# One inference step of a two-layer hybrid decoder: memory attention moved forward, output weights loaded in slices, one layer's weight remainders on GpSimd, and filler products in the routing

## The chip, the cores and the metric

The kernel runs on one core of one Trainium2 chip. The metric is the device time of one execution in microseconds (us). The kernel is written by hand for the five engines: TensorE (PE in the profile; PEld is its weight load), VectorE (DVE), ScalarE (ACT), GpSimd (POOL) and SyncE (SP), which here only issues DMA transfers. Each engine works through its own list of instructions in order, and the engines wait for each other by semaphores that only count up.

## The reference, cut to what matters

There are 512 prompt tokens and 8 x 4 sample tokens, all fp32, of width 1024. Each of two layers computes a token mixer (retention in layer 0, forgetting attention over shared keys in layer 1) and beside it attention over 256 memory tokens; both go through one output projection `w_o`, then a norm, then a two-level mixture of 32 experts, then a norm.

```python
for l in range(DEPTH):
    tok = retention(...)  # layer 0: then head_norm and a gate
    # layer 1: tok = forgetting_attention(...)
    mem_out = memory_attention(mq, mem_k[l], mem_v[l])       # softmax(q k) v, 4 heads of 64
    mixed = jnp.concatenate([tok, mem_out], axis=-1) @ w_o[l]
    x = layer_norm(DEEPNORM_ALPHA * x + mixed, ln1_g[l], ln1_b[l])
    ffn = hierarchical_moe(x, w_group[l], b_group[l], w_route[l], b_route[l], w_up[l], w_down[l])
    x = layer_norm(DEEPNORM_ALPHA * x + ffn, ln2_g[l], ln2_b[l])
```

The prompt's memory keys and values are computed from `mem_prompt`; those of the sample groups come from a cache, 256 KB of keys and 256 KB of values for each of the 8 groups and each layer.

## The kernel before, in words

Tokens are handled in five tiles: four of 128 prompt tokens (`i` = 0 to 3) and one of the 32 sample tokens (`i` = 4). The large projections are computed in a split form: an operand is rounded to a shorter form of fp32, the remainder (operand minus its rounded form) is kept beside it, and `split_product` (L828) adds up three products: rounded by rounded (L832), rounded by remainder (L833), remainder by rounded (L834). For the output weights ScalarE rounds (`round_weights`, L1678) and VectorE subtracts (`weights_remainder`, L2169), in eight pieces `k` of 128 rows of `w_o` each; the mixed columns are treated likewise tile by tile (`mix_rounded` L1683, `mix_remainder` L2174).

The stage around the change runs in this order, once for each layer:

1. Token mixer. In layer 0 the sample heads' states are updated (VectorE L2503), then the sample rows are normed and gated, and TensorE turns the gated rows tile by tile (L1352) and ScalarE copies them to `MX` (L1927). In layer 1 TensorE multiplies the page values in four groups (`fs_pv`, L1601 and L1606), VectorE picks out each head's part (L2600 to L2605), and the result's rows are turned (L1614) and copied (L2052).
2. `mem_attention`: for each prompt tile, logits on TensorE (L898), a maximum on VectorE (`top`, L2097), exponentials on ScalarE (`weights`, L1719), scaling by the reciprocal sum on VectorE (`scale`, L2111), a turn on TensorE (L914), copies of the turned weights on ScalarE (L1736) and VectorE (L2105), products with the values (L926), a copy of the result (L1739). In between, the eight cached key blocks of the sample groups are turned (`keys`, L936), copied (L1725), and the samples' logits are computed (`sample_logits`, L944).
3. `project_and_route`: two half tiles of 512 columns for each of the five tiles (`project_tile`), 24 products each. The first half tile waits for the weights' remainders one by one. Between the half tiles come the sample part of memory attention, the turns of normed rows (`cols_of`, L826) and the router's products (`router_tile`, L996). VectorE follows with the residual (L2200), the norm (L2182 to L2190) and the routing (`route_tile`, `choose`, `to_slots`), which ends in a table of slots.
4. `experts`: 16 pairs of experts. GpSimd gathers the rows of a pair by indirect DMA (L667), TensorE turns them (L1073) and multiplies (L1092 and L1112), and GpSimd scatters the result (L671).

SP's queue sets the order of the loads. In `mem_keys` it issues the eight key blocks of a layer, in `output_weights` the two column halves of `w_o` and the router's weights, in `mem_values` the cached values, in `experts` the expert weights. The first expert weights go into the buffer that holds the rounded output weights, so they wait for the last half tile of the projection:

```python
sp.wait_ge(S("wo_mm"), 10 * (l + 1))
up_weights(l, 0, 0)
```

TensorE has a function that issues products whose result nobody reads (`keep_clock`, L811: 128 by 512 columns of plain fp32), used before the change at the expert stage's end and between stages.

Of the kernel before, what the change touches and what calls it, by code (L numbers as in the profile page):

```python
# [19 lines left out]
ALU = mybir.AluOpType  # L20
# [3 lines left out]
P = 128  # L24
# [104 lines left out]
def build(nc, x_prompt, x_sample, mem_prompt, state_ret, cache_fox_k, cache_fox_v, cache_fox_logf, cache_mem_k,  # L129
# [12 lines left out]
    with ctx:  # L142
# [293 lines left out]
        def _(sp):  # L436
# [19 lines left out]
            def output_weights(l):  # L456

                sp.wait_ge(S("fm_mm"), 2 if l == 0 else 10)
                if l:
                    sp.wait_ge(S("fs_pv"), DB // 2)  # L460
                else:
                    sp.wait_ge(S("rr"), 2 * ST + RH)
                for half in range(2):
                    sp.dma_start(wo_v[:, :, 512 * half:512 * half + 512], cols(w_o[l], 512 * half, 512 * half + 512)) \
                        .then_inc(S("wo_in"), 16)
# [8 lines left out]

            def mem_keys(l):

                if l == 0:
                    sp.wait_ge(S("st_out"), 16 * RH)
                else:
                    sp.wait_ge(S("fs_pv"), DB // 2)  # L480
                    sp.wait_ge(S("tk_cp"), 2 * NT + FH // 2)
                for b in range(DB):
                    sp.dma_start(mkc[:, b], cache_mem_k[l, b].rearrange("(t p) h d -> p t (h d)", p=P)) \
                        .then_inc(S("mk_in"), 16)
# [126 lines left out]
            mem_keys(0)  # L611
            output_weights(0)
# [38 lines left out]
            mem_keys(1)  # L651
            output_weights(1)
# [12 lines left out]
        def _(pool):  # L665
# [113 lines left out]
            def by_row(a, *shape):  # L779
# [13 lines left out]
                .then_inc(S("qbd"), 1)  # L793
            dispatch(1)
# [9 lines left out]
        def _(pe):  # L804
# [97 lines left out]
            def mem_attention(l):  # L902
# [45 lines left out]
                for i in range(ST):  # L948
                    turn(i)
                    if i + 2 < ST:  # L950
                        mem_logits(l, i + 2)
                    if i == 0:
                        pe.wait_ge(S("mk_in"), 16 * DB * (l + 1))
                        pe.wait_ge(S("qmb"), l + 1)
                    keys(2 * i)
                    if i == ST - 1:
                        sample_logits(0)
                        sample_logits(1)
                    values(i)
                    keys(2 * i + 1)  # L960
                sample_logits(2)
                sample_logits(3)
# [37 lines left out]
            def project_tile(l, i, halves=(0, 1)):  # L1000
# [3 lines left out]
                for half in halves:  # L1004
# [21 lines left out]
            def project_and_route(l):  # L1026
# [22 lines left out]
                mm(ranks[:, 2:3], C("ones"), cnt[:, 0:1], start=False, stop=True).then_inc(S("rank_mm"), 1)  # L1049
                router_tile(l, NT - 2)  # L1050
# [12 lines left out]
                slots_of(l, 3, NT).then_inc(S("slot_mm"), 1)  # L1063
                pe.wait_ge(S("places"), 4 * l + 3)
# [273 lines left out]
            mem_logits(0, 0)  # L1338
            pe.wait_ge(S("rst"), 2 * ST + RH)
            for i in range(NT):  # L1340
                n = ROWS[i]
                if i == ST:
                    pe.wait_ge(S("rcp"), 2 * ST + RH)
# [1295 lines left out]
```

## Time and profile before

| | |
|---|---|
| runs | 1388.87, 1391.94, 1394.74 us (median 1391.94) |
| the profiled execution | 1388.74 us, its span 1387.1 us |
| TensorE / VectorE / ScalarE / GpSimd busy | 86% / 34% / 27% / 8% of the span |
| DMA | 318.99 MB, 230 GB/s over the span |
| mean granted TensorE clock | 0.932 of full |

The span runs from the first to the last instruction of one profiled execution. A row of a timeline gives an instruction's start and length, the engine, its line in the kernel, its operation, what it writes and reads, and in brackets the idle time of the engine ahead of it and what ended it. The chain of waits is followed back from the last instruction to what released each step. A TensorE product of plain fp32 stands as two rows, one of the split form as one.

### The profile page before, as it was taken

Reading aid. Unit: us, or ns where it says so; the run is one execution under the profiler, and the core shown is the slowest. Engines: PE = TensorE matmul, PEld = TensorE weight load, DVE = VectorE, ACT = ScalarE, POOL = GpSimd, SP = SyncE. Lnnn points to the kernel's source line nnn. Section 1 sums busy time; section 2 is a strip of 40 time slices with the busy share of each in tenths; the row PEclk is TensorE's granted clock in tenths of the full one; section 3 lists DMA queues with packets and bytes.
Section 4 is the critical chain, followed back from the end, with each engine's and each line's share of the span. In section 5 each row is a group of like instructions: output and inputs, shape, how many; then the busy total and the mean of one; then the engine's idle time right before and its main releaser. Section 6 shows DMA issues by size and latency. Waiting matters only on the chain.

```text
span 1387.1 us, 17592 instructions
## 1 busy us (share of the span) xinstructions
PE 1186.0 (86%) x7027; PEld 781.1 (56%) x7027; DVE 472.2 (34%) x1000; ACT 377.8 (27%) x781; POOL 115.4 (8%) x138
## 2 busy tenths in 40 slices
PE   7999998789799777788999988898899799787784
PEld 6999987567634222234879975573576443232231
DVE  3662118565710000003822119535566400000015
ACT  4122325631022111112232317621621122111114
POOL 0000013000011111100200020000000111111100
PEclk9999999899689999999999978987999699999996
DMA  8222323801899999977221406153403999999943
GB/s 326 73 81 92 106 62 108 272 16 47 335 398 424 425 425 426 425 330 271 69 92 61 160 28 216 55 175 129 119 31 152 424 419 424 425 425 426 426 181 119
DMA packets 102882, 318.99 MB, mean 230 GB/s; under 512 B 23166, under 2 KB 56078, under 8 KB 78490
## 3 DMA queue, kind: packets, MB, share of 16 engines
q1 hardware_dynamic: 89866, 287.63, 53.1%
q0 software_dynamic: 12944, 30.36, 5.7%
q8 instruction: 50, 0.82, 0.2%
q14 instruction: 22, 0.18, 0.0%
HBM read 302.23 MB, written 31.44 MB: 241 GB/s over the span
## 4 chain that ended last, share of the span: by engine, by line
PE 53%; DMA 27%; DVE 12%; ACT 3%; issue 2%; SPq 1%; POOLq 0%; DVEq 0%; ACTq 0%
DMA weight_ring<-in_w_up_dram 21%; PE ps L832 9%; PE ps L834 8%; PE ps L833 8%; PE ps L1092 7%; PE ps L1112 2%; DMA work<-stream_rows,ints 2%; DVE work L2559 2%; DVE small L2565 1%; DVE weight_ring_r L2169 1%; DMA weight_ring<-in_w_kv_shared_dram 1%; PE ps L996 1%; SPq L497 1%; PE ps L853 1%; PE ps L1606 1%
## 5 line engine op out<-in xcount | busy, mean ns | idle before, releaser
L2359 DVE TENSOR_TENSOR work<-ps,work 128x256 f32<-128x256 f32 x32 | 13.6, 425 | 427.2 <-ACT work L1788 427.2
L1092 PE MATMUL ps<-expert_weights,work 128*64 128x512 f32 x480 | 123.7, 634 | 33.9 <-DMA expert_weights<-in_w_up_dram 31.5
L1092 PE MATMUL ps<-weight_ring,work 128*64 128x512 f32 x512 | 117.2, 602 | 31.7 <-DMA weight_ring<-in_w_up_dram 31.7
L834 PE MATMUL ps<-mix_cols_r,weight_ring_r 128*128 128x272 f32 x352 | 103.4, 294 | 0.0
L1092 PEld LDWEIGHTS ps<-weight_ring,work 128*64 128x64 f32 x512 | 39.8, 138 | 107.8 <-issue 79.1
L1092 PEld LDWEIGHTS ps<-expert_weights,work 128*64 128x64 f32 x480 | 37.8, 145 | 108.6 <-issue 59.8
L833 PE MATMUL ps<-weight_ring_r,mix_cols_r 128*128 128x384 f32 x256 | 86.9, 339 | 0.0
L1788 ACT ACTIVATE work<-ps 128x256 f32<-128x256 f32 x32 | 12.3, 384 | 261.0 <-PE ps L1092 261.0
L1798 ACT ACTIVATE work<-ps,small 128x512 f32<-128x512 f32 x64 | 40.5, 684 | 124.6 <-PE ps L1112 121.1
L832 PE MATMUL ps<-expert_weights_r 128*128 128x512 f32 (+1 forms) x160 | 66.5, 415 | 6.3 <-DVE weight_ring_r L2169 6.1
L834 PEld LDWEIGHTS ps<-mix_cols_r,weight_ring_r 128*128 128x128 f32 x352 | 67.9, 193 | 0.0
L1112 PE MATMUL ps<-expert_weights,work 128*64 128x512 f32 x240 | 58.4, 597 | 9.8 <-DVE work L2361 6.7
L1112 PE MATMUL ps<-mix_cols,work 128*64 128x512 f32 x256 | 58.5, 597 | 9.7 <-DVE work L2361 6.7
L832 PE MATMUL ps<-mix_cols_r,weight_ring_r 128*128 128x272 f32 x208 | 63.7, 306 | 1.8 <-DVE weight_ring_r L2163 1.8
L833 PE MATMUL ps<-weight_ring_r,expert_weights_r 128*128 128x512 f32 (+1 forms) x160 | 63.5, 397 | 0.0
L834 PE MATMUL ps<-expert_weights_r,mix_cols_r 128*128 128x512 f32 (+1 forms) x160 | 63.4, 396 | 0.0
L833 PE MATMUL ps<-x_cols_r,weight_ring_r 128*128 128x272 f32 x208 | 61.6, 296 | 0.0
L667 POOL DMA_INDIRECT work<-stream_rows,ints x32 | 34.0, 1063 | 274.0 <-PE ps L1073 250.1
L2163 DVE TENSOR_TENSOR weight_ring_r<-weight_ring,weight_ring_r 128x1536 fp32r<-128x1536 f32 (+1 forms) x18 | 28.7, 1636 | 63.9 <-ACT weight_ring_r L1674 34.8
L1073 PEld LDWEIGHTS ps<-const,work 128*128 128x128 f32 x256 | 32.2, 196 | 31.9 <-issue 29.5
L671 POOL DMA_INDIRECT expert_rows<-work,ints x32 | 32.1, 1004 | 206.0 <-ACT work L1798 200.6
L833 PEld LDWEIGHTS ps<-weight_ring_r,mix_cols_r 128*128 128x128 f32 x256 | 48.7, 190 | 0.0
(472 smaller groups left out, 2264.3 us busy)
## 6 DMA issues: line engine op xcount, KB each, us to landing
weight_ring<-in_w_up_dram SPq DMA_DIRECT2D x64, 1024.0 KB, 18.7
expert_weights<-in_w_up_dram SPq DMA_DIRECT2D x56, 1024.0 KB, 18.2
mix_cols<-in_w_down_dram SPq DMA_DIRECT2D x32, 1024.0 KB, 21.6
expert_weights<-in_w_down_dram SPq DMA_DIRECT2D x30, 1024.0 KB, 20.6
weight_ring<-in_w_in_a_dram SPq DMA_DIRECT2D x8, 1536.0 KB, 6.6
weight_ring<-in_w_o_dram SPq DMA_DIRECT2D x4, 2048.0 KB, 12.6
weight_ring<-in_w_kv_shared_dram SPq DMA_DIRECT2D x4, 1536.0 KB, 9.1
expert_weights<-expert_rows SPq DMA_DIRECT2D x6, 1024.0 KB, 9.3
```

What stands on the lines that cost most here:

```text
L497: sp.dma_start(WU[b][:, k], w_up[l].rearrange("g e (p k) f -> p (g e) k f", p=P) [:, bass.ds(pair * 2 + b % 2, 1), k].rearrange("p a k f - ...
L667: pool.indirect_dma_start(xg, None, xs[l], bass.IndirectOffsetOnAxis(tokens, 0), bounds_check=TOK - 1, oob_is_err=False).then_inc(landed, 16)
L671: pool.indirect_dma_start(ys, bass.IndirectOffsetOnAxis(rows, 0), yb, None, bounds_check=2 * TOK - 1, oob_is_err=False).then_inc(landed, 16)
L832: mm(o, a_r, b_r, start=(k == 0), stop=False)
L833: mm(o, a_r, b_lo, start=False, stop=False)
L834: return mm(o, a_lo, b_r, start=False, stop=(k == KD - 1))
L1073: last = tr(bank(2 + half, P * k, P * k + P), xg_k[:, :, kk], ident)
L1092: last = mm(bank(0, rows=(t.start, t.stop)), xgT[:, k, t], up[j][:, k, :], start=(k == 0), stop=(k == KD - 1))
L1112: last = mm(bank(4 + half, rows=(t.start, t.stop)), hid_cols[:, f, t], down[j][:, f, 512 * half:512 * half + 512], start=(f == 0), stop=(f ...
L1798: last = af(yb[:, 512 * half:512 * half + 512], bank(4 + half), ACT.Copy, scale=wslot[:, i:i + 1])
L2163: v.tensor_tensor(w_lo(m)[:, k, :], w_raw(m)[:, k, :], w_r(m)[:, k, :], ALU.subtract) \
L2559: last = v.scalar_tensor_tensor(rows[:, i, 0:w], bank(b, o, o + w), cq[:, i, h:h + 1], fnb[:, h % 2, 0:w], ALU.add, ALU.add)
```

## The change

It has five parts. (1) In `mem_attention` the first two tiles' logits, maxima and, where the order allows, exponentials and scaling are placed ahead of or among the last steps of the token mixer; the samples' rows (layer 0) and the pages' rows (layer 1) are turned inside memory attention, after the first tile's values. (2) The output weights are loaded in slices of `k` and in layer 1 rounded ahead of memory attention's copies; in layer 0 two of eight roundings go into it. (3) In layer 1 the remainders are computed on GpSimd. (4) In the projection the half tile (2, 0) is placed ahead of the turns of tile 0, and the rest follows. (5) `keep_clock` products are added at four places of the routing and the start of the experts. ScalarE also runs two exponentials of one column whose result is not used.

```diff
             def keys_and_output_weights(l):          # SP
+                if l == 0:
+                    sp.wait_ge(S("rr"), 2 * ST + RH)
+                    mem_keys(0, 4, DB)
+                    output_slices(0, 0, 3)
+                    output_slices(0, 4, 6)
+                    sp.wait_ge(S("st_out"), 16 * RH)
+                    mem_keys(0, 0, 4)
+                    output_slices(0, 3, 4)
+                    output_slices(0, 6, KD)
+                else:
+                    sp.wait_ge(S("tk_cp"), 2 * NT + FH // 2)
+                    mem_keys(1, 0, 6)
+                    for q in range(3):
+                        sp.wait_ge(S("fs_pv"), q + 1)
+                        sp.wait_ge(S("wo_in"), 64 + 16 * q)
+                        output_slices(1, 3 * q, min(3 * q + 3, KD))
                     sp.wait_ge(S("fs_pv"), DB // 2)
+                    mem_keys(1, 6, DB)
...
+            for k in range(KD):                      # GpSimd, ahead of dispatch(1)
+                pool.wait_ge(S("wo_r"), KD + k + 1)
+                nc.gpsimd.tensor_tensor(wo_lo[:, k, :], wo_v[:, k, :], wo_r[:, k, :], ALU.subtract).then_inc(S("pool_q"), 1)
             dispatch(1)
...
             def mem_attention(l, last_rows, last_rows_done):   # TensorE
+                turn(0)
+                mem_logits(l, 2)
+                values(0)
+                last_rows()
+                turn(1)
+                mem_logits(l, 3)
+                last_rows_done()
+                pe.sem_inc(S("tok_done"), 1)
+                pe.wait_ge(S("mk_in"), 16 * DB * (l + 1))
+                pe.wait_ge(S("qmb"), l + 1)
+                keys(0)
+                values(1)
...
             def project_tile(l, i, halves=(0, 1)):
-                        if j == 10 * l:
-                            pe.wait_ge(S("wo_lo"), KD * l + k + 1)
+                        if j == 0:
+                            pe.wait_ge(S("wo_lo"), k + 1)
+                        elif j == 10:
+                            pe.wait_ge(S("pool_q"), 8 + k)
...
                 project_tile(l, 1, (1,))             # project_and_route
+                project_tile(l, 2, (0,))
                 cols_of(2 * l + 1, 0)
-                for i in range(2, NT):
+                project_tile(l, 2, (1,))
+                router_tile(l, 0)
+                cols_of(2 * l + 1, 1)
+                for i in range(3, NT):
...
+                pe.wait_ge(S("wo_ev"), 10 * l + 8)
+                keep_clock(7 - 2 * l, 4)
                 router_tile(l, NT - 2)
...
                 slots_of(l, 3, NT).then_inc(S("slot_mm"), 1)
+                pe.wait_ge(S("wo_ev"), 10 * l + 10)
+                keep_clock(5 + 2 * l, 3)
                 pe.wait_ge(S("places"), 4 * l + 3)
...
+                keep_clock(5 + 2 * l, 6)             # experts
                 pe.wait_ge(S("slots"), 3 * l + 1)
                 pe.wait_ge(S("xg_in"), 16 * (s + 1))
                 turn_rows().then_inc(S("xg_free"), 1)
+                keep_clock(5 + 2 * l, 2)
...
                 last.then_inc(S("fs_pv"), 1)         # page values of layer 1
+                if q == 0:
+                    pe.wait_ge(S("fs_c"), 2)
+                    pe.wait_ge(S("fs_c2"), 2)
+                    mem_logits(1, 0)
+                    mem_logits(1, 1)
...
+                weights(0)                           # ScalarE, mem_prompt
+                if l == 0:
+                    gated_columns(2)
+                    gated_columns(3)
+                weights(1)
+                if l:
+                    for q in range(3):
+                        act.wait_ge(S("wo_in"), 64 + 16 * (q + 1))
+                        round_weights(3 * q, min(3 * q + 3, KD))
                 for i in range(ST):
                     act.wait_ge(S("mp_t"), 2 * (n0 + i) + 1)
...
+                    if i == 0 and l == 0:
+                        act.wait_ge(S("head_sd"), 4)
+                        af(hrs[:, ST * RH:], hmv[:, ST * RH:, 1], ACT.Sqrt, bias=eps_hn[:, 0:1]).then_inc(S("head_sd"), 1)
+                        af(row_sq[:, 0:1], eps_ln, ACT.Exp)
...
+                    if i == 3:
+                        keys(4)
+                        round_some(0, 1)
+                        keys(5)
+                        round_some(1, 2)
...
+            mem_top(0, 0)                            # VectorE, layer 0
+            mem_top(0, 1)
             norm_and_gate(ST, NS, range(RH), 2 * ST + RH).then_inc(S("head_sd"), 1)
+            mem_scale(0, 0)
             mem_queries(0)
...
                 dve.wait_ge(S("fs_n"), q + 1)        # VectorE, layer 1, page group q
+                if q < 2:
+                    mem_top(1, q)
+                if q == 1:
+                    mem_scale(1, 0)
```

## Rows read from the trace of the kernel before

**Rows 1.** Windows of the expert stage, layer 0 (us, busy us of engines, clock, DMA share, GB/s).
```profile
390.00:395.00 5.00, 4.50 (x26) 2.00 (x22) 0.85 (x2) 1.21 (x3) 0.09 (x1) 1.00 0.88 297
...
440.00:580.00 140.00, 107.70 (x506) 41.73 (x502) 7.64 (x18) 23.56 (x44) 17.16 (x17) 1.00 1.01 426
```

**Rows 2.** SP's queue: the first expert weights of each layer (start, us, line).
```profile
352.37 2.00 SPq L497 DMA_DIRECT2D expert_weights<-in_w_up_dram  x4
...
1063.43 2.04 SPq L497 DMA_DIRECT2D expert_weights<-in_w_up_dram  x4
```

**Rows 3.** Chain of waits, layer 0, attention to projection (start us, us, what).
```profile
249.17 1.28 ACT L1719
...
261.22 0.09 ACT work L1719
...
277.06 4.63 DVE weight_ring_r L2169 x4
...
287.08 0.50 PE ps L832
```

**Rows 4.** Timeline of TensorE: the turns of tile 0 in both layers.
```profile
309.42 1.19 PE L826 MATMUL ps<-const,x_rows 128*128 128x128 f32 x8 [2.09 <-DVE x_rows L2190]
...
1022.16 1.09 PE L826 MATMUL ps<-const,x_rows 128*128 128x128 f32 x8 [2.08 <-DVE x_rows L2190]
```

**Rows 5.** Chain of waits, layer 0, products behind that idle time.
```profile
313.17 0.43 PE ps L832
...
314.16 0.23 PE ps L832
```

**Rows 6.** Timeline of VectorE, layer 0, end of retention and first maxima.
```profile
241.24 1.22 DVE L2503 SCALAR_TENSOR_TENSOR x_cols<-x_cols,ps 128x1024 f32<-128x1024 f32 x1 [0.84 <-PE ps L1323]
...
244.19 1.65 DVE L2473 SCALAR_TENSOR_TENSOR work<-work,small 32x128 f32<-32x128 f32 x6
...
249.42 1.22 DVE L2097 TENSOR_REDUCE small<-ps 128x4 f32<-128x1024 f32 x1
...
252.64 1.22 DVE L2111 TENSOR_TENSOR work<-work,small 128x1024 f32<-128x1024 f32 x1
```

**Rows 7.** Timeline of ScalarE, layer 0, copies of the gated columns.
```profile
243.43 1.51 ACT L1927 ACTIVATE mix_cols<-ps 128x768 f32<-128x768 f32 x2 [1.58 <-PE ps L1352]
```

**Rows 8.** Timeline of TensorE and ScalarE, layer 1, memory attention.
```profile
956.75 2.00 PE L898 MATMUL ps<-mem_kt,mix_cols 64*128 64x256 f32 x16
...
966.09 1.97 PE L914 MATMUL ps<-const,work 128*128 128x128 f32 x8 [5.78 <-DVE work L2111]
...
988.71 7.68 ACT L1678 ACTIVATE expert_weights_r<-weight_ring 128x1024 fp32r<-128x1024 f32 x8
```

**Rows 9.** Chain of waits, layer 1: third exponentials; end of the first half tile.
```profile
973.96 1.94 ACT work L1719 x8
...
1000.78 0.44 PE ps L969 x4
```

**Rows 10.** Timeline of GpSimd and VectorE, layer 0: two instructions at one time.
```profile
203.59 3.47 POOL L734 TENSOR_TENSOR weight_ring<-expert_weights,const 128x1536 f32<-128x1536 f32 x1 [3.95 <-ACT weight_ring L1888]
...
204.54 0.56 DVE L2459 TENSOR_TENSOR expert_weights<-ps,const 128x384 f32<-128x384 f32 x1 [6.14 <-PE ps L1242]
```

**Rows 11.** Page, DMA issues: count, KB each, median us from issue to landing.
```profile
weight_ring<-in_w_in_a_dram SPq DMA_DIRECT2D x8, 1536.0 KB, 6.6
weight_ring<-in_w_o_dram SPq DMA_DIRECT2D x4, 2048.0 KB, 12.6
```

**Rows 12.** Chain of waits, layer 0: gather, two pairs' products, filler products.
```profile
371.33 8.63 DMA work<-stream_rows,ints
...
383.21 9.83 PE ps L1092 x32
...
398.76 6.87 PE ps L1092 x32
...
625.07 2.58 PE ps L811 x6
```

More of the change, by code:

```diff
@@ L473, in output_weights @@
                     .then_inc(s, 16)
[L475 to L484, printed above, removed]
             def mem_values(l):
@@ L946, in sample_logits @@
                     last.then_inc(S("ms_l"), 1)
[L948 to L960, printed above, removed]
+                turn(0)
[10 more added lines that the diff above has]
+                values(1)
+                keys(1)
+                turn(2)
+                keys(2)
+                values(2)
+                keys(3)
+                turn(3)
+                keys(4)
+                sample_logits(0)
+                keys(5)
+                sample_logits(1)
+                values(3)
+                keys(6)
                 sample_logits(2)
+                keys(7)
                 sample_logits(3)
@@ L1338, in _ @@
             mem_logits(0, 0)
+            pe.wait_ge(S("rcp"), 2 * ST + RH)
+            mem_logits(0, 1)
             pe.wait_ge(S("rst"), 2 * ST + RH)
[L1340 to L1343, printed above, removed]
-                    mem_logits(0, 1)
-                    pe.wait_ge(S("head_sd"), 6)
-                else:
-                    pe.wait_ge(S("gated"), i + 1)
+            for i in range(ST):
+                pe.wait_ge(S("gated"), i + 1)
                 if i >= 2:
@@ L1350, in _, with sample_rows_turned, sample_rows_copied @@
                 for h in range(RH):
-                    o = 2048 + 1024 * (i % 2) + n * h
-                    last = tr(ps[:, o:o + n], R[0:n, i, P * h:P * h + P], ident[0:n, 0:n])
+                    o = 2048 + 1024 * (i % 2) + P * h
+                    last = tr(ps[:, o:o + P], R[:, i, P * h:P * h + P], ident)
                 last.then_inc(S("tk_mm"), 1)
-            pe.wait_ge(S("tk_cp"), NT)
-            pe.sem_inc(S("tok_done"), 1)
-            mem_attention(0)
+            pe.wait_ge(S("tk_cp"), ST)
+            def sample_rows_turned():
+                pe.wait_ge(S("head_sd"), 6)
+                for h in range(RH):
+                    last = tr(bank(7, NS * h, NS * h + NS), R[0:NS, ST, P * h:P * h + P], ident[0:NS, 0:NS])
+                last.then_inc(S("tk_mm"), 1)
+            def sample_rows_copied():
+                pe.wait_ge(S("tk_cp"), NT)
+            mem_attention(0, sample_rows_turned, sample_rows_copied)
             project_and_route(0)
@@ L1919, in _ @@
             sample_row_out(RH - 1)
-            for i in range(NT):
-                n = ROWS[i]
-                if i == ST:
-                    act.wait_ge(S("head_sd"), 4)
-                    af(hrs[:, ST * RH:], hmv[:, ST * RH:, 1], ACT.Sqrt, bias=eps_hn[:, 0:1]).then_inc(S("head_sd"), 1)
-                act.wait_ge(S("tk_mm"), i + 1)
-                o = 2048 + 1024 * (i % 2)
-                af(MX[:, 0:6, P * i:P * i + n], ps[:, o:o + 6 * n].rearrange("p (h n) -> p h n", h=6), ACT.Copy) \
-                    .then_inc(S("tk_cp"), 1)
+            af(row_sq[:, 0:1], eps_ln, ACT.Exp)
+            gated_columns(0)
+            gated_columns(1)
             mem_prompt(0)
@@ L2046, in _ @@
                 rows_turned(q).then_inc(S("fs_c"), 1)
-            act.wait_ge(S("fs_step"), 3)
-            for q in range(GR):
-                for r in range(2):
-                    rr = (64 * r, 64 * r + 64)
-                    src = bank(4, P * q, P * q + P, rows=rr).rearrange("p (b a c) -> p a b c", b=2, a=8)
-                    last = af(MX[rr[0]:rr[1], 0:6, SEQ + 2 * DS * q:SEQ + 2 * DS * q + 2 * DS]
-                              .rearrange("p a (b t) -> p a b t", t=DS), src[:, 0:6, :, DS * r:DS * r + DS], ACT.Copy)
-            last.then_inc(S("fs_step"), 1)
             mem_prompt(1)
@@ L2131, in mem_sample @@
                 v.tensor_scalar(nmx[:, 0:2], mx[:, 0:2], -1.0, None, ALU.mult).then_inc(S("ms_step"), 1)
-                weights_remainder(l, 4, KD)
+                if l == 0:
+                    weights_remainder(0, 4, KD)
                 dve.wait_ge(S("ms_step"), 8 * l + 2)
```

146 lines of the change are left out of this document (89 added, 57 removed).

## The prediction

> **What bounds the kernel now.** I read the windows of the expert stage first, then SP's issues, then the chain of waits through the stage between attention and routing, once per layer. In the expert stage the DMA engines are full: 426 GB/s over 140 us, with one gap, 297 GB/s in the five us when the first pair is late [rows 1]. TensorE waits for weights there. So the stage's length is fixed by bytes, and only its start can move. SP issues its first transfer at 352.37 us in layer 0 and 1063.43 us in layer 1 [rows 2], each the moment the last product of the output projection (wo_mm 10, then 20) frees the buffers. The reader should take from this that a microsecond saved before that last product is a microsecond of the span, while one saved between it and the first expert pair counts only as far as it closes the gap.
>
> Three things can be seen ahead of that product. In layer 0 memory attention starts late: ScalarE loads its Exp table at 249.17 and its third set of exponentials begins at 261.22. Then the first tile's products wait for the weights' remainders, which VectorE only starts at 277.06; the eighth of them releases its product at 287.08 [rows 3]. In layer 1 it is the same: eight roundings in a row from 988.71 [rows 8], and the first half tile ends at 1000.78 [rows 9]. Third, in both layers TensorE stands idle for 2.09 and 2.08 us ahead of the transposes of token tile 0 [rows 4]; in layer 0 the granted clock falls behind that idle time and products that take 0.23 us each take 0.43 [rows 5].
>
> **Layer 0, attention and remainders.** In the new order VectorE's first maximum follows its last state update, which ends at 241.24 + 1.22 = 242.46 [rows 6]. A maximum is 1.22 + about 0.2, so the two are ready at 244.0 and 245.4. ScalarE meanwhile loads the table (1.28, now beside this) and copies gated tiles 0 and 1 (1.51 for two [rows 7]) until about 246.05; four exponentials (1.94 with their reads [rows 9]) end at 248.0. VectorE does the sample rows' norm in between (from 242.46 to 245.84 before, 3.4 us [rows 6]), so to 248.75, then scales (0.18 + 1.22) to 250.2, fills the queries (1.1) to 251.3, copies, scales tile 1 to 254.4, gates the sample rows (1.2) to 255.6 and takes the third maximum to 257.0. The third exponentials start there: 4.2 us before 261.22. The change adds two more table loads (Sqrt, then Exp again) and two dummy activations on ScalarE, 2 x 1.28 + 2 x 0.3 = 3.2 us. They lie between 252 and 255.1, under VectorE's chain; without that cover they cost up to 3.2. From the third exponentials to the end of the sample logits the order of ScalarE's work takes 16 us before (261.22 to 277.06 [rows 3]); two roundings (0.96 each, 7.68 / 8 [rows 8]) join it, so it ends near 274.6. But VectorE has two of eight remainders done by then. From the third, at 275.0: two of 1.16 (4.63 / 4 [rows 3]), the sample maximum 0.85, four of 1.16, to 282.8 and the eighth product there instead of at 287.08: 4.3 us. Bounds: 1 (the maximum that opens the chain waits for late key caches, whose first four now queue behind 2.5 MB of weights) to 5.5 (the roundings fit wholly into ScalarE's waits). I take 4.3.
>
> **Layer 0 and 1, products moved ahead of tile 0's transposes.** Half a tile of projection, 24 x 0.23 = 5.5 us, now stands where the idle time was; tile 0's rows arrive at the time they did, 2.1 us into it. Layer 0 gets back 2.09 + 0.3 on the transposes + 8 x 0.20 of slow products = 4.0; layer 1 gets 2.08 + 0.2 = 2.3 (no slow products follow there). What is late next is tile 1's norm, due some 4 us before its transposes are reached. Bounds 2.1 to 4.0 and 0 to 2.3.
>
> **Layer 1, attention and remainders.** The logits of tiles 0 and 1 (2.00 us [rows 8]) move in front of the second page group, so the last page product ends at 959.0 instead of 956.9, and TensorE's queue behind it waits 2.1. In exchange maxima, exponentials and the first scaling are done among the groups. The first transposes run near 960 (before: 966.09 [rows 8]). ScalarE now has all eight roundings (7.7 [rows 8]) ahead of its first copy of the turned weights: 956.1 to 963.8, so that copy ends at 964.4. The copies of the page rows (1.7), formerly ahead of everything, follow, and the third exponentials start near 968 to 969.5, against 973.96 [rows 9]. From there the old order takes 16 us to the last sample logit: 984 to 985.5. Nothing is left to round, so 24 products run in 5.5 us and end near 990.3: 10.5 us before 1000.78. I take off 1.0, since TensorE is idle for 2 us near 963 and may then work at 0.43 for a stretch, as it did behind the idle time in layer 0 [rows 5]; 9.5 is left.
>
> This stands on two things. The weights arrive in three slices, each issued only when the one before it has landed and a page group is done. A transfer of 1536 KB lands in 6.6 us [rows 11]: 949.9, 956.5, and 961.5 for the smaller third. ScalarE needs the third at 961.8, so there is no slack: 9 us each would cost 6. And the remainders are GpSimd's, behind its last copy and ahead of the second layer's row transfers, which come 40 us later. No row shows this size there. Nearest are 3.47 us for 1536 columns [rows 10], 2.26 ns per column, so 2.3 us; VectorE's 1.22 for 1024 [rows 6] is the bound below, and 2.3 + 1.22, if each is kept waiting by one VectorE instruction, above. Eight take 18.5 from 957, to 975.5, or 28 to 985: either way done before the product that needs them.
>
> The nearest pair of rows shows no hindrance: VectorE's 0.56 us inside the 3.47 us of GpSimd [rows 10]; but that VectorE instruction reads PSUM and one operand in SBUF. The Trainium skill ("SBUF — State Buffer", section "Who interferes with whom") says that a VectorE instruction with two SBUF inputs and a GpSimd instruction that reads SBUF exclude each other for their whole length. Layer 1's three scalings and its first mix remainder are of that kind, and no row here has such a pair; by the rule the term would be about 6 instead of 9.5 (the third rival).
>
> **Routing.** Unused products of 2.58 / 3 = 0.86 us at the full clock [rows 12], 1.72 at the lower: four ahead of router tile 3, three ahead of the weights' sums, six and two ahead of the first pair. They fill waits for VectorE, for the gather (8.63 us from its issue at 371.33 [rows 12], which the products cannot shorten) and for ScalarE. If the clock is up when the pair starts, its products take 6.87 instead of 9.83 [rows 12], and its sums and transposes half. The first pair would then be done 2 to 4 us earlier, against the gap of 5 x (1 - 297/426) = 1.5 us of bytes [rows 1]. I count 1.5 in layer 0 and nothing in layer 1, where I assume no gap. Below nothing: four products overrun the 2.5 us wait by 1 us at the full clock and 4 at the lower, so up to 3 lost per layer.
>
> **The sum.** 4.3 + 4.0 + 9.5 + 2.3 + 1.5 = 21.6 us, from the profiled execution's 1388.74 (span 1387.1): 1367. That execution lies 3.2 under the median of the runs, 1391.94, from which the sum gives 1370.3. I forecast **1369**.
>
> **The rivals.**
> 1. *The chain through ScalarE takes back part* (late key caches, the uncovered table loads, TensorE at its lower clock, the unused products overrunning): both attention terms at their low ends, 1 and 4, the moved products 4.0 + 2.3, routing -2: 9 us, 1380 to 1383. For it: ScalarE is busy without a break in layer 0 from 257 by my count. Against: the third exponentials are 4 to 5 us early in both layers by row prices alone.
> 2. *The slices are the bound (the other side).* ScalarE stands in order in front of the third slice with every copy of memory attention behind it. By the other row, 12.6 us for 2048 KB of the same tensor [rows 11], the slices land at 956, 968.5 and 981 and the first copy is 19 us late: layer 1 loses 8.6 in place of 9.5 gained, about 1388. From 13.6 us each the kernel is slower than before; at 15 each, 1396. Against: those 12.6 us were behind eight key transfers, while DMA shows nothing else to do here.
> 3. *GpSimd and VectorE exclude each other.* Up to 2.3 us each for three scalings and a remainder, half of it on the path: 3.5 us, 1372 to 1373. Rows 10 speak neither for it nor against it. The page of the Trainium skill named above speaks for it.
> 4. *The unused products cost more than the gap*: 3 us per layer instead of -1.5: 1376 to 1377. From rows 5 the clock falls only behind idle time, and TensorE comes out of dense products there, so I hold it unlikely.
> 5. *The order does not bind*: something else sets the end of the projection and nothing moves: 1389 to 1392.
>
> **How the numbers follow.** Forecast 0.40, with its own range 1363 to 1374; rival 1 0.20, rival 3 0.16, rival 4 0.06, rival 2 0.08 (half of it within, half slower), rival 5 0.05 (0.02 of it slower, the rest within); more than I count, below 1362, 0.05. About 0.5% (7 us) is what a measurement of this kernel can tell from no change: faster by more than that, below 1385, 0.87; within, 0.07; slower, 0.06. Leaving out 0.05 below and about 0.13 above, the range is 1361 to 1383.
>
> **What would show it.** Right: SP's first expert transfer near 344 in layer 0 and some 19 us or more earlier than 1063.43 in layer 1; TensorE without idle time ahead of tile 0's transposes; the first half tile of layer 1 as 24 products of 0.23 without a wait; GpSimd's eight remainders at about 2.3 us; 390 to 400 us after the same shift at over 400 GB/s; expert stages of the same length. Wrong: ScalarE waiting for a slice ahead of its first copy in layer 1, VectorE's scalings longer than 1.22 or waiting beside GpSimd, or the clock at half in the first tile's products.

## The result: 9 us gained, where 21 were forecast

The changed kernel takes 1381.95 us (median of 13 runs, 1370.57 to 1388.57), against 1390.01 for the kernel before, run beside it (13 runs, 1383.72 to 1397.62). The ratio is 0.9935 with a 95% interval of 0.9911 to 0.9959: 9 us, with 3 us on either side. The forecast was 1369, its range 1361 to 1383. The sign was right, and the time lies inside the range, at its upper end; the gain came to less than half. The profiled execution took 1382.01 us, its span 1380.3, 6.8 us under the span before.

The page after has the same bytes and about the same products; GpSimd does more.

```profile
PE 1199.4 (87%) x7087; PEld 783.5 (57%) x7087; DVE 476.6 (35%) x992; ACT 380.3 (28%) x785; POOL 132.5 (10%) x146
...
DMA packets 100882, 318.99 MB, mean 231 GB/s; under 512 B 23214, under 2 KB 56126, under 8 KB 76490
```

Executions of one kernel differ by some us in stages that nothing touched, so a start time alone says little. I cut each trace at events that bound the changed stages and compare distances: A, from VectorE's last state update (its start) to SP's first expert transfer of layer 0; B, from there to the third pair's first up-weights; C, from the end of the last page product to SP's first expert transfer of layer 1. The rows e1 to b5 are the experiments further down; square brackets hold 95% intervals.

| kernel | last update | A | B | C | time, ratio to before |
|---|---|---|---|---|---|
| before | 241.24 | 111.1 | 40.7 | 106.6 | 1390.01 |
| changed | 241.64 | 104.7 | 39.8 | 107.7 | 1381.95, 0.9935 |
| e1 | 243.39 | 104.5 | 39.1 | 96.0 | 1366.75, 0.985 [0.978, 0.992] |
| e2 | 248.44 | 104.6 | 39.4 | 94.6 | 1365.34, 0.9835 [0.9753, 0.9918] |
| e3 | 248.51 | 104.5 | 39.5 | 99.3 | 1374.69, 0.9884 [0.9813, 0.9955] |
| e4 | 246.51 | 104.6 | 39.1 | 107.8 | 1382.58, one run |
| b1 | 246.03 | 109.7 | 39.2 | 104.7 | 1382.31, one run |
| b2 | 243.12 | 104.7 | 42.1 | 107.8 | 1387.30, one run |
| b3 | 250.91 | 104.5 | 39.6 | 93.0 | 1366.37, 0.9832 [0.9798, 0.9867] |
| b4 | 246.53 | 102.7 | 40.2 | 93.0 | 1370.55, 0.9866 [0.9828, 0.9903] |
| b5 | 241.41 | 102.5 | 39.2 | 93.0 | 1360.54, 0.9783 [0.9743, 0.9824] |

C has a catch: TensorE computes the logits of tiles 0 and 1 (2.0 us) behind its start in the kernel before and in b1, and ahead of its start in all the others. The forecast for layer 1, 11.8 us, allowed for this (the last page product 2.1 us later), so of C it asked 13.9 less. Counted from the end of the first page group instead, ahead of these logits in every kernel, layer 1 takes 120.2 us before, 123.3 in the changed kernel, 110.2 in e2 and 108.6 in b3.

Forecast against measured, before to changed: A 8.3 less, and it is 6.4 less; B 1.5 less, and it is 0.9 less; layer 1 from its first page group 11.8 less, and it is 3.0 *more* (C alone 1.1 more). Most of what is missing is there. The stretch between B and that page group, which the change touches only by key loads at its end, lies between 539.3 (e2) and 550.4 us (b2) in these eleven executions, 550.1 before and 547.2 in the changed kernel: a span alone can't tell what a stage gained. These rows of SP's queue answer to [rows 2]:

```profile
346.35 2.04 SPq L504 DMA_DIRECT2D expert_weights<-in_w_up_dram  x4
...
1056.54 2.04 SPq L504 DMA_DIRECT2D expert_weights<-in_w_up_dram  x4
```

**Layer 1.** SP, ScalarE, GpSimd and TensorE of the changed kernel in memory attention (start, length, engine, line, operation, in brackets the idle time ahead; the last row but one is the moved logits, 956.75 in [rows 8]):

```profile
933.32 13.91 SPq L457 DMA_DIRECT2D weight_ring<-in_w_o_dram  x3
...
946.12 7.85 ACT L1723 ACTIVATE expert_weights_r<-weight_ring 128x1024 fp32r<-128x1024 f32 x8
954.20 0.60 ACT L1793 ACTIVATE work<-ps 128x512 f32<-128x512 f32 x1 [0.23 <-PE ps L922]
968.86 0.38 ACT L1808 ACTIVATE mix_cols<-ps 128x256 f32<-128x256 f32 x1 [14.06 <-PE ps L934]
...
947.27 18.50 POOL L801 TENSOR_TENSOR weight_ring_r<-weight_ring,expert_weights_r 128x1024 fp32r<-128x1024 f32 x8 [126.77 <-ACT expert_weights_r L1723]
...
933.20 2.00 PE L906 MATMUL ps<-mem_kt,mix_cols 64*128 64x256 f32 x16
...
966.83 2.00 PE L934 MATMUL ps<-work,mem_kv 128*64 128x128 f32 x16 [9.80 <-issue]
```

The second rival is out: eight roundings run in 7.85 us without a break, and no slice is waited for. GpSimd's remainders take 18.50 / 8 = 2.31 us each, as estimated. But TensorE stands 9.80 us and ScalarE 14.06. "issue" names no releaser, so the reader must ask which engine ought to have come. It is VectorE, beside GpSimd:

```profile
946.52 1.50 DVE L2694 TENSOR_REDUCE work<-work 128x64 f32<-128x768 f32 x1
948.06 1.63 DVE L2695 TENSOR_SCALAR work<-work,small 128x64 f32<-128x64 f32 x1
949.73 2.27 DVE L2696 COPY work<-work 128x64 f32<-128x64 f32 x1
952.03 0.96 DVE L2691 TENSOR_TENSOR work<-ps,const 128x768 f32<-128x768 f32 x1
...
954.58 2.06 DVE L2695 TENSOR_SCALAR work<-work,small 128x64 f32<-128x64 f32 x1
956.67 2.26 DVE L2696 COPY work<-work 128x64 f32<-128x64 f32 x1
959.06 0.30 DVE L2166 MEMSET mem_queries<- 128x288 f32 x1
959.39 6.61 DVE L2169 COPY mem_queries<-mix_cols 64x32 f32<-64x32 f32 x4
966.03 0.69 DVE L2194 COPY work<-ps 128x512 f32<-128x512 f32 x1
```

The last row is the copy that TensorE's products at 966.83 use. The same small instructions in the kernel before:

```profile
954.93 0.25 DVE L2604 TENSOR_SCALAR work<-work,small 128x64 f32<-128x64 f32 x1
955.22 0.20 DVE L2605 COPY work<-work 128x64 f32<-128x64 f32 x1
...
960.38 0.74 DVE L2087 COPY mem_queries<-mix_cols 64x32 f32<-64x32 f32 x4
```

The copy of 64 columns took 0.20 us there, the scaling 0.25, the four copies of the queries 0.74 together. Here they take 2.27 and 2.26, 1.63 and 2.06, and 6.61: 13.2 us more. Each ends 0.1 to 0.25 us behind an end of a GpSimd instruction (947.27 plus multiples of 2.31). The reductions in the same stretch and the product that reads PSUM keep their 1.5 and 0.96. VectorE looks busy throughout, which is why no view lists a wait.

**Layer 0.** VectorE's first maximum starts 1.4 us behind the last update's start (6.9 before), and the third exponentials 14.7 behind it (20.0): 5.3 gained, 4.2 forecast. Then 2.1 go back, at a wait for the late key caches, which the prediction had only in the low bound of this term and in the first rival:

```profile
256.37 0.47 ACT L1764 ACTIVATE work<-ps,small 128x256 f32<-128x256 f32 x1 [0.40 <-DVE small L2179]
...
260.44 0.66 PE L944 MATMUL ps<-const,x_cols 128*128 128x128 f32 x4 [2.75 <-DMA x_cols<-in_cache_mem_k_dram]
...
284.33 0.50 PE L840 MATMUL ps<-expert_weights_r 128*128 128x512 f32 x1 [0.17 <-DVE weight_ring_r L2255]
...
310.04 1.04 PE L834 MATMUL ps<-const,x_rows 128*128 128x128 f32 x8
```

The eighth product answers to the 287.08 of [rows 3]; the transposes of tile 0 have lost the idle time of [rows 4].

**Routing.** The windows behind the first pair now move 348 and 410 GB/s (384 to 394 us; SP's transfer is 6.0 us earlier than in [rows 2], so 384 to 389 answers to the 297 GB/s of [rows 1]). The gap is smaller, and not closed.

```profile
384.00:389.00 5.00, 3.48 (x20) 1.63 (x16) 0.58 (x2) 0.78 (x2) 0.00 (x0) 1.00 0.96 348
389.00:394.00 5.00, 4.59 (x22) 1.96 (x24) 0.27 (x1) 1.59 (x4) 0.99 (x1) 1.00 0.97 410
```

### The profile page after: what moved, and what is told of

Read it like the earlier page. It is cut to its first block, busy times and chain, and to the rows that moved or that the text cites. A ratio compares the mean times of both kernels' runs of the same rounds, so it can differ in the third digit from the quotient of the medians.

```text
span 1380.3 us, 17720 instructions
## 1 busy us (share of the span) xinstructions
PE 1199.4 (87%) x7087; PEld 783.5 (57%) x7087; DVE 476.6 (35%) x992; ACT 380.3 (28%) x785; POOL 132.5 (10%) x146
## 4 chain that ended last, share of the span: by engine, by line
PE 56%; DMA 25%; DVE 11%; ACT 3%; issue 2%; SPq 1%; DVEq 0%; POOLq 0%; ACTq 0%
DMA weight_ring<-in_w_up_dram 21%; PE ps L840 9%; PE ps L842 8%; PE ps L841 8%; PE ps L1122 7%; PE ps L1142 3%; PE ps L819 2%; DMA work<-stream_rows,ints 1%; DVE work L2650 1%; DVE small L2656 1%; SPq L504 1%; PE ps L861 1%; PE ps L1576 1%; PE ps L1603 1%; PE ps L1016 1%
## 5 line engine op out<-in xcount | busy, mean ns | idle before, releaser
L1122 PE MATMUL ps<-expert_weights,work 128*64 128x512 f32 x480 | 118.6, 611 | 28.9 <-DMA expert_weights<-in_w_up_dram 28.8
L1142 PE MATMUL ps<-expert_weights,work 128*64 128x512 f32 x240 | 59.4, 605 | 9.6 <-DVE work L2447 6.1
L842 PE MATMUL ps<-expert_weights_r,mix_cols_r 128*128 128x512 f32 (+1 forms) x160 | 62.8, 393 | 0.0
L819 PE MATMUL ps<-const 128*128 128x512 f32 x94 | 51.7, 701 | 1.8 <-DVE ints L2452 1.8
L1872 ACT ACTIVATE work<-ps 128x512 f32<-128x512 f32 x64 | 34.7, 595 | 54.2 <-PE ps L1103 54.2
```

The source lines that it names most:

```text
L819: mm(bank(b), ident, const_t[:, lo:lo + 512], start=True, stop=True)
L842: return mm(o, a_lo, b_r, start=False, stop=(k == KD - 1))
L1122: last = mm(bank(0, rows=(t.start, t.stop)), xgT[:, k, t], up[j][:, k, :], start=(k == 0), stop=(k == KD - 1))
L1142: last = mm(bank(4 + half, rows=(t.start, t.stop)), hid_cols[:, f, t], down[j][:, f, 512 * half:512 * half + 512], start=(f == 0), stop=(f ...
L1872: last = af(xgT[:, 4 * half:4 * half + 4, :], bank(2 + half).rearrange("p (k n) -> p k n", k=4), ACT.Copy)
```

## The experiments

**e1: GpSimd starts late.** The changed kernel, its remainders behind VectorE's queries.

```diff
+            pool.wait_ge(S("qmb"), 2)
             for k in range(KD):
                 pool.wait_ge(S("wo_r"), KD + k + 1)
```

> The changed kernel, with GpSimd's eight remainders of layer 1 started only when VectorE has filled the layer's sample queries (near 953 us instead of 947). My theory: the 11 us that are missing in layer 1 are VectorE's small scalings and copies, each held for one GpSimd instruction. Then TENSOR_SCALAR 128x64 is back at 0.25 us, COPY 128x64 at 0.20 and the four copies of the queries at 0.74 us together; the third exponentials start 10 to 13 us before 971.65, SP's first expert transfer of layer 1 comes 8 to 12 us before 1056.54, and the time is 1370 to 1374. Rival (the slices, the clock or the order of ScalarE's work set the end of layer 1's attention): the small instructions shrink but the first expert transfer moves by 2 us or less, about 1380. A second question, for VectorE's scalings with two inputs in SBUF, which now fall beside GpSimd: 1.22 us each if those do not exclude each other, up to 3.5 if they do (then the gain is 4 to 7 us smaller).

VectorE, then GpSimd:

```profile
948.21 0.25 DVE L2696 TENSOR_SCALAR work<-work,small 128x64 f32<-128x64 f32 x1
948.50 0.20 DVE L2697 COPY work<-work 128x64 f32<-128x64 f32 x1
...
949.15 0.74 DVE L2170 COPY mem_queries<-mix_cols 64x32 f32<-64x32 f32 x4
...
950.86 2.55 DVE L2185 TENSOR_TENSOR work<-work,small 128x1024 f32<-128x1024 f32 x1
...
954.58 1.07 DVE L2180 TENSOR_SCALAR small<-small 128x4 f32<-128x4 f32 x1
...
957.86 1.23 DVE L2185 TENSOR_TENSOR work<-work,small 128x1024 f32<-128x1024 f32 x1
...
967.19 3.21 DVE L2261 TENSOR_TENSOR mix_cols_r<-mix_cols,expert_weights_r 128x1024 fp32r<-128x1024 f32 x1
...
949.97 22.65 POOL L802 TENSOR_TENSOR weight_ring_r<-weight_ring,expert_weights_r 128x1024 fp32r<-128x1024 f32 x8 [131.82 <-DVE mem_queries L2170]
```

The small instructions are back to their lengths and C is 11.7 us shorter; nothing else was edited. What now lies beside GpSimd shows the exclusion that the third rival spoke of: of four VectorE instructions of 1.2 us with two inputs in SBUF, two take 2.55 and 3.21, and two keep 1.23. GpSimd pays as well: its eight take 22.65 instead of 18.50. The two that keep 1.23 (at 957.86 and 963.56) start 0.02 and 0.03 us ahead of a GpSimd instruction, and it is that one which takes 3.43 and 3.42 instead of 2.33. So whoever comes second waits, on either side. Here this costs little: without GpSimd (e2) C is 1.4 us shorter. The time is 3.3 us below the expected 1370 to 1374, and e2's is 3.7 below what was expected for it; in their profiles the stretch ahead of the first page group is 4.1 and 7.9 us shorter than in that of the changed kernel.

**e2: the remainders back on VectorE.**

```diff
-            for k in range(KD):
-                pool.wait_ge(S("wo_r"), KD + k + 1)
-                nc.gpsimd.tensor_tensor(wo_lo[:, k, :], ...)
 ...
-                if l == 0:
-                    weights_remainder(0, 0, 4)
+                weights_remainder(l, 0, 4)
 ...
-                if l == 0:
-                    weights_remainder(0, 4, KD)
+                weights_remainder(l, 4, KD)
```

> The changed kernel, with layer 1's remainders given back to VectorE in the old places (four after the first mix remainder, four after the sample logits' maximum), GpSimd doing none. My theory: no instruction of VectorE is stretched, third exponentials near 959 (ScalarE's roundings, which end at 954, are late next), the first four remainders lie in VectorE's 6.4 us of idle time ahead of the maximum, the last four follow it and cost the first half tile 0.7 us: SP's first expert transfer of layer 1 some 11 to 12.5 us before 1056.54, time 1369 to 1372, so GpSimd buys nothing. Rival A (GpSimd is worth its place once it is out of the way of the queries): 4 to 6 us later than the kernel with GpSimd started late. Rival B (slices, clock, ScalarE's order): 2 us or less of gain, about 1380.

```profile
967.96 4.62 DVE L2248 TENSOR_TENSOR weight_ring_r<-weight_ring,expert_weights_r 128x1024 fp32r<-128x1024 f32 x4
974.48 0.69 DVE L2208 TENSOR_REDUCE small<-ps 128x2 f32<-128x512 f32 x1 [1.90 <-PE ps L949]
...
975.29 4.62 DVE L2248 TENSOR_TENSOR weight_ring_r<-weight_ring,expert_weights_r 128x1024 fp32r<-128x1024 f32 x4
```

C falls to 94.6, below e1's 96.0, and the time to 1365.34. Four remainders lie in time that VectorE had free: it still waits 1.90 us for the sample logits behind them. Rival A is refuted: GpSimd's place bought nothing even out of the way of the queries. With the roundings done early (ScalarE, in both kernels), VectorE alone had the time. C is 12.0 us under the kernel before; from the first page group on it is 10.1, where the forecast had 11.8.

**e3: another form of copy.** GpSimd untouched; VectorE's copies from SBUF to SBUF become sums over an axis of length one.

```diff
-                v.tensor_copy(fres[:, q, 0, :], fres[:, q, 1, :])
+                v.tensor_reduce(fres[:, q, 0, :], fres[:, q, 1, :].unsqueeze(2), AX.X, ALU.add)
```

The queries' four copies are changed in the same way.

> The changed kernel, GpSimd where it is, with only the form of VectorE's copies between tiles in SBUF changed: COPY 128x64 of the page rows and COPY 64x32 of the queries become sums over an axis of length one, in both layers (the scalings TENSOR_SCALAR 128x64 stay as they are). My theory: what waits for GpSimd is the form of instruction, since the TENSOR_REDUCE 128x768 within GpSimd's stretch kept its 1.5 us. Then the two late page rows' copies go from 2.27 to 0.2 to 0.3 us each and the queries' four from 6.6 to about 0.8, while the scalings still take 1.6 to 2.1; layer 1's first expert transfer 7 to 10 us before 1056.54, time 1372 to 1375. Rival (any small VectorE instruction that reads and writes SBUF is held): the sums take 1.6 to 2.3 us as the copies did, no gain, about 1382.

```profile
950.89 1.63 DVE L2696 TENSOR_SCALAR work<-work,small 128x64 f32<-128x64 f32 x1
952.55 0.22 DVE L2697 TENSOR_REDUCE work<-work 128x64 f32<-128x64 f32 x1
...
955.38 1.79 DVE L2696 TENSOR_SCALAR work<-work,small 128x64 f32<-128x64 f32 x1
...
957.88 0.76 DVE L2169 TENSOR_REDUCE mem_queries<-mix_cols 64x32 f32<-64x32 f32 x4
...
959.61 3.19 DVE L2185 TENSOR_TENSOR work<-work,small 128x1024 f32<-128x1024 f32 x1
```

Same data, same place, GpSimd beside it: 0.22 where the copy took 2.27, 0.76 where four took 6.61. The scalings, left as they were, are still held, and the one of 1024 columns now falls beside GpSimd and takes 3.19. The cause is the form of instruction; C is 8.4 us shorter. The page that the prediction cited ("SBUF — State Buffer", section "Who interferes with whom", the Trainium skill) names these forms too: copies and tensor_scalar can enter modes that take the port pair shared with GpSimd, tensor_reduce cannot. The traces agree, with 2.27 against 0.22 us.

**e4: key caches ahead of weights, layer 0.**

```diff
                     output_slices(0, 0, 3)
-                    output_slices(0, 4, 6)
                     sp.wait_ge(S("st_out"), 16 * RH)
                     mem_keys(0, 0, 4)
+                    output_slices(0, 4, 6)
```

> The changed kernel, with one transfer of layer 0's output weights (1024 KB) issued behind the last four key caches instead of ahead of them. My theory: TensorE's 2.75 us of waiting for the key caches at 260.44, and ScalarE's 2.35 behind it, are the price of the queue: the wait falls to under 1 us and the eighth product of the first half tile comes 1.5 to 2.5 us before 284.33. Rival (ScalarE's work or VectorE's remainders take that time anyway): the wait goes, and the eighth product stays within 0.7 us of 284.33. Time within 1378 to 1384 either way, too little for a single time to show.

The wait is gone (TensorE's first key transposes at 265.18 have no idle time), and A is 104.6, as without the edit. But the two executions differ in another way, which the windows ahead of attention show (busy, granted clock, DMA share, GB/s): the changed kernel, then e4.

```profile
236.00:243.00 7.00, 6.28 (x90) 1.00 0.63 243
```
```profile
236.00:243.00 7.00, 7.00 (x64) 0.50 0.49 190
```

At half clock TensorE is late itself, and A is 104.5 to 104.7 with either order (the old one in e1, e2, e3 and b2, the new one in e4 and b3). At full clock the old order gives 104.7, the new one 102.7 and 102.5 (b4, b5, which hold this edit and no other in layer 0's attention). So the key wait costs 2.0 us where the clock is up; where it isn't, TensorE comes later and no wait for the keys is left even in the old order (e1). This rests on one execution with the old order at full clock and two with the new; e4 alone could not tell.

**b1: the kernel before, with the moved products alone.**

```diff
                 project_tile(l, 1, (1,))
+                project_tile(l, 2, (0,))
                 cols_of(2 * l + 1, 0)
-                for i in range(2, NT):
+                project_tile(l, 2, (1,))
+                router_tile(l, 0)
+                cols_of(2 * l + 1, 1)
+                for i in range(3, NT):
```

> The kernel before, with nothing of the change but the order of the projection (half of tile 2 and router tile 0 ahead of tile 0's and tile 1's transposes). Counted from the eighth product of the first half tile to SP's first expert transfer, layer 0 takes 65.3 us before and 62.0 in the changed kernel; from the end of layer 1's first half tile it is 62.6 and 61.0. My theory: these 3.3 and 1.6 us are the moved products alone (my prediction said 4.0 and 2.3), so this kernel shows 61.3 to 62.3 and 60.3 to 61.3, TensorE without idle time ahead of tile 0's transposes, and a time of 1382 to 1390. Rival (they come from the earlier attention, with no VectorE or ScalarE work left over into the projection): 64 to 65.3 and over 62.

```profile
293.77 0.51 PE L832 MATMUL ps<-expert_weights_r 128*128 128x512 f32 x1 [0.16 <-DVE weight_ring_r L2173]
...
319.47 1.04 PE L826 MATMUL ps<-const,x_rows 128*128 128x128 f32 x8
...
355.71 2.00 SPq L497 DMA_DIRECT2D expert_weights<-in_w_up_dram  x4
...
997.65 0.60 PE L969 MATMUL ps<-const,work 128*128 128x128 f32 x4
```

From the eighth product (293.77) to SP's transfer are 61.9 us, 3.4 under the 65.3 of before; the changed kernel has 62.0. In layer 1, from the transposes that end the first half tile, 61.1 (1058.70 - 997.65), 62.8 before, 61.1 changed: 1.7. So this edit was worth 3.4 and 1.7 (forecast 4.0 and 2.3), all of it its own. Part of the 0.6 is what came late next: router tile 1 now waits 0.36 us for ScalarE's copy of the columns (0.35 in layer 1).

**b2: no unused products in the routing.** The four calls of keep_clock in the routing and the waits ahead of two of them are taken out.

> The changed kernel without the fifteen unused products per layer in the routing. From the last product of the projection to the third pair's weights layer 0 takes 40.7 us before and 39.8 in the changed kernel, layer 1 40.2 and 39.7. My theory: the products are worth this 0.5 to 1 us, since the first pair's 32 products took 7.09 instead of 9.83; without them the pair is back at 9 to 10 us and the distance at 40.3 to 41. Rival (the gap is closed by other work, or the transfers set the distance): 39.4 to 40.1. Time 1378 to 1390, too little for a single time to show.

The first pair's products take 10.10 us here; in the changed kernel they take 7.09:

```profile
379.76 10.10 PE L1118 MATMUL ps<-expert_weights,work 128*64 128x512 f32 x32 [1.17 <-ACT work L1866]
```
```profile
364.09 5.00 PE L819 MATMUL ps<-const 128*128 128x512 f32 x6
...
379.01 7.09 PE L1122 MATMUL ps<-expert_weights,work 128*64 128x512 f32 x32
```

B is 42.1, the longest of the table, as my theory wanted. But three executions without the products spread: 40.7 (before), 42.1 (b2) and 39.2 (b1, whose pair took 8.44 us, as the clock came back earlier within it). With them all eight lie between 39.1 and 40.2. The means, 40.7 and 39.5, say 1.2 us, near the forecast's 1.5; with one execution of each kernel that is a likelihood, not shown. The products did not hold the clock: three of the second set take 5.00 us, the lower level; they bring it back ahead of the pair. In layer 1 the distance is 40.3 without and 39.7 with them, within the spread.

**b3, b4, b5: the best of it.** b3 is the changed kernel with e2 and e4, the remainders spread over VectorE's waits, the queries of layer 1 filled ahead of the page groups, and ScalarE's last rounding behind its first copy.

```diff
+                    weights_remainder(1, 0, 1)        # ahead of mem_scale(1, 2)
+                    weights_remainder(1, 1, 2)        # ahead of copy(3)
+                    weights_remainder(1, 2, 7)        # behind mix_remainder(1, 0)
 ...
+            mem_queries(1)
             for q in range(GR):
                 dve.wait_ge(S("fs_pv"), q + 1)
 ...
+                    if i == 0 and l:
+                        round_weights(KD - 1, KD)
```

> The changed kernel with layer 1's remainders on VectorE, spread over its waits (one ahead of the scaling of tile 2, one ahead of the last copy, five after the first mix remainder, one after the sample maximum), the queries of layer 1 filled before the page groups, the last rounding of layer 1 behind ScalarE's first copy, and one 1024 KB transfer of layer 0's weights behind the key caches. From e2: the remainders give 0.7 us, the queries and the rounding together 1.0, the keys 1.2. Counted from the end of the last page product to SP's first expert transfer, layer 1 took 107.7 us in the changed kernel and 94.6 with VectorE's remainders in the old places: 92.5 to 93.5 here. Time 1360 to 1364. Rival (in layer 1 the sample logits of TensorE are late next): 94.0 or more, about 1365.

C is 93.0, as expected, 1.6 under e2. The time is a miss: the median, 1366.37, lies above the expected 1360 to 1364 and is no better than e2's. The profiled execution, the slowest of the six (1374.29), lost more ahead of attention (last update at 250.91); whether the others did is not shown. b4 takes up that loss: it adds five and six unused products in two waits at the start of the sample states' updates:

```diff
+            keep_clock(2, 5)
             pe.wait_ge(S("rst"), 2 * ST)
 ...
             def sample_state(h):
+                if h == 1:
+                    keep_clock(3, 6)
```

> b3 with eleven more unused products, five and six, in TensorE's two waits at the start of the sample states' updates (1.4 and 1.8 us). In four of six profiled executions the granted clock was at half from there to layer 0's attention, and the updates came 3.15 us apart instead of 2.06; it fell behind these waits each time. Theory: with the waits filled the clock stays up to 243 us, the updates are 2.06 us apart in the profile, and the median falls by 2 to 5 us under b3's, to 1356 to 1360. Rival (the clock falls for another reason): updates 3.15 apart as often as before, and the same time as b3, or 0 to 2 us more for the products.

The clock stayed up and the updates are 2.06 us apart, but the products cost more than the waits:

```profile
225.05 4.53 PE L816 MATMUL ps<-const 128*128 128x512 f32 x10
232.16 5.42 PE L816 MATMUL ps<-const 128*128 128x512 f32 x12
```

I had priced them as split-form products of 0.23 us; a plain one stands as two rows and takes 0.9. The median was 1370.55, a miss. b5 has one and two of them:

```diff
-            keep_clock(2, 5)
+            keep_clock(2, 1)
 ...
-                    keep_clock(3, 6)
+                    keep_clock(3, 2)
```

> b4 with one and two unused products in the two waits instead of five and six. b4's products took 0.9 us each (4.53 us for five, two passes each), not the 0.23 I had reckoned with, so they overran the waits of 1.1 and 1.8 us by 7.1 us and gave back what the clock had saved. Theory: three products fit; the updates come 2.06 us apart, the last one starts at 241 to 243 us instead of 246.53, and the median is 3 to 6 us under b4's, 1363 to 1367. Rival (three products are too few): updates 3.15 us apart, the last at 247 to 251, and the same time as b3, 1366.

VectorE's last two updates in b3 and in b5:

```profile
247.77 1.22 DVE L2591 SCALAR_TENSOR_TENSOR x_cols<-x_cols,ps 128x1024 f32<-128x1024 f32 x1 [1.93 <-PE ps L1350]
250.91 1.22 DVE L2591 SCALAR_TENSOR_TENSOR x_cols<-x_cols,ps 128x1024 f32<-128x1024 f32 x1 [1.93 <-PE ps L1350]
```
```profile
239.35 1.22 DVE L2594 SCALAR_TENSOR_TENSOR x_cols<-x_cols,ps 128x1024 f32<-128x1024 f32 x1 [0.84 <-PE ps L1352]
241.41 1.22 DVE L2594 SCALAR_TENSOR_TENSOR x_cols<-x_cols,ps 128x1024 f32<-128x1024 f32 x1 [0.84 <-PE ps L1352]
```

1360.54 us, ratio 0.9783 (0.9743 to 0.9824): 30 us under the kernel before, 21 under the changed one, and 2.5 under what was expected. The interval overlaps that of b3 (0.9798 to 0.9867). That the three products hold the clock up in every execution is not shown; one profile and six times speak for it.

## Why the prediction was wrong

The span was forecast 21.6 us shorter and came 6.8 shorter. The time fell where rival 1 had put it, 1380 to 1383, but by chance: that rival had layer 1's attention gain 4 and the routing lose 2.

- **The step that failed** is layer 1's: that GpSimd's remainders are "either way done before the product that needs them" and so off the path. They were done in time, at the price and the moment that I gave. But I asked only when they end, not whom they hold while they run. Attention in layer 1 was to gain 9.5 and lost 4.7 (3.0 more from the first page group on, though the moved products gave 1.7): 14.2 us. Of these 13.2 are VectorE's held instructions; e1 and e2 return 11.7 and 13.1, and e3 shows by what.
- **The third rival had the mechanism and the wrong victims.** It counted three scalings and a remainder with two inputs in SBUF and took 3.5 us (half of four times 2.3 is 4.6). In the changed kernel those fell behind GpSimd's stretch and kept their 1.23 us. Held were eight small instructions with one input, 13.2 us, all of them in VectorE's queue ahead of the first copy that TensorE waits for. [rows 10] had no instruction of that form, and a pair of rows without the form says nothing on it.
- **The rest of layer 1 was nearly right**: with GpSimd out of the way it is 10.1 us shorter from the first page group on (e2), 11.8 forecast, and 11.6 in b3. The slices came in time.
- **Layer 0**: 6.4 of 8.3. The chain to the third exponentials gained 1.1 more than forecast, the key caches, which I had left to the first rival, took 2.1 back. Of the other parts of that rival, both table loads lay under VectorE's chain, as forecast, and the clock stayed up there; the four unused products put off router tile 3 by 0.8 us (4.8 behind SP's first transfer, 4.0 before), which B, 0.9 shorter, does not show.
- **Moved products**: 3.4 and 1.7 instead of 4.0 and 2.3 (b1). **Routing**: 0.9 instead of 1.5, and what part of it the unused products make is not settled.
- **The measure held**: from SP's first transfer of layer 1 to the end are 321.5 to 325.4 us in all eleven executions. e2's stages give 18.0 us (A 6.6, B 1.4, layer 1 10.1), and its ratio, 0.9835, allows 11 to 34: it agrees, and can't say more.

## What to carry to other kernels

Work handed to an idle engine is paid for by the engine that it excludes: list what that engine's neighbour runs in the same stretch, by form of instruction, down to the 0.2 us copies, and price each small one at a whole instruction of the other side. An instruction that another engine holds looks busy (2.27 us for a copy of 0.20, no idle time), so compare its mean with the same line elsewhere before trusting a busy share. And measure stages between events of one trace; a change of a few us in one is lost in what other stages do by themselves.

## What I had not expected of the hardware

- A 64x32 copy of 0.18 us took 1.65 on average (6.61 / 4) beside GpSimd, a 128x4 scaling of 0.17 us 1.07 (e1); a reduction that copies the same 64x32 took 0.19 (e3).
- The exclusion holds GpSimd too: eight instructions took 22.65 us beside VectorE's two-input ones (e1), 18.50 without.
- Between 230 and 250 us the granted clock fell to half in seven of the nine executions in the table that lack b4's and b5's products (not in those of before and the changed kernel), behind TensorE's waits of 1.1 to 1.4 and 1.8 us. Those two have the same waits (1.4 and 1.8 us), so why it falls in one execution and not in another is open. The updates then come 3.15 instead of 2.06 us apart, and the last starts at 243.1 to 250.9 instead of 241.2 and 241.6: up to what the whole change gained, in a stage that it does not touch.
